# Last feed-forward block: the up product with its weights stationary and both halves of the input moving

## The chip, the cores and the metric

The kernel runs on one core of one Trainium2 chip. The metric is the device time of one execution in microseconds. The core has a matrix engine (PE in the rows, with its weight loads shown apart as PEld), a vector engine (DVE), a scalar engine (ACT), a general engine (POOL) and an engine that issues most of the DMAs (SP). They run at the same time and wait for one another through semaphores.

## The reference

Two transformer stacks run one after the other on 256 rows of 1024 numbers, in fp32. The change lies in the very last block, the feed-forward part of the second stack:

```python
D_FF_2 = 4 * D_MODEL          # 4096
...
    u = rms_norm_2(x, g_mlp_pre) @ w_up
    u = jnp.square(jax.nn.relu(u))
    x = x + rms_norm_2(u @ w_down, g_mlp_post)
    return x
```

Here x is 256 x 1024, w_up is 1024 x 4096 and w_down is 4096 x 1024. The gain g_mlp_pre can be multiplied into w_up, and the row factor 1/rms of the norm can be applied after the product, since it is one number per row of x.

## The kernel before, in words

**Precision by halves.** Every fp32 operand of a large product is split in two: a high half (`dense_high`, `xT_hi`, `hT_hi`), which is the value rounded to the reduced fp32 type of PE, and a low half (`dense_low`, `xT_lo`, `hT_lo`), which is the rest. A product is then three products: high x high, high x low and low x high (`three_products`, L1549 to L1551).

**Weights.** They come in units of 1 MB (128 partitions x 2048 numbers). For each unit ACT makes the high half (`make_high`, L486 with the gain, L479 without) and DVE the low half (`make_low`, L506 and L497), in that order. The up product `mu` has 16 units, two for each of its 8 slabs of 512 columns: part 0 holds the rows k = 0 to 3 of w_up in blocks of 128, part 1 the rows k = 4 to 7. The down product `md` has 16 units of two blocks of 128 rows each. There are four places for high halves, so that unit n + 4 can be made once unit n has been used (`consumed`).

**Up product.** Slab 0 is made by `split_first`, the slabs 1 to 7 by `split_use`. In both a 128 x 128 block of x (turned, so that its columns are rows of x) is the stationary operand and 512 columns of w_up move:

```python
for c in range(NT):                       # two blocks of 128 rows of x
    for kk in range(4):
        k = 4 * part + kk
        ins = three_products(G[2 * (s % 2) + c][:, 0:ph.width], xT_hi[:, k, c * P:(c + 1) * P],
                             xT_lo[:, k, c * P:(c + 1) * P], w_hi[:, at], w_lo[:, at],
                             k == 0, k == KD - 1)
```

So a slab is 2 x 8 x 3 = 48 products of 512 columns, and its result stands in two PSUM banks with rows of x on the partitions. ACT takes the relu with the row factor out of PSUM (`relu`, L1483), DVE squares it (`relu_squared`, L2992). The down product needs it turned, so PE makes eight transposes of 128 x 128 into the banks T0 and T1 (`squared_turn`, L1509) halfway through the next slab, the last eight after the first products of the down product (`last_squared`). From there ACT copies the high half (`hidden_high`, L1151) and DVE subtracts it for the low half (`hidden_low`, L2362).

**Order on ACT and DVE.** Each runs one list in order. For a slab s it is: the two units of slab s + 1 (after slab 7 the first two units of `md`), then the halves of slab s - 1, then relu or square of slab s. After the last slab both make the rest of `md`, unit by unit (`rest_high`, `rest_low`). POOL does nothing in this block.

**Down product** (`split_down`): 24 products of 512 columns for each unit; the last four units are done for one block of rows and then for the other.

## Time and profile before

| what | value |
|---|---|
| median of 3 runs | 1849.55 us (1849.3 to 1850.25) |
| the profiled execution, its time | 1849.51 us |
| the profiled execution, its span | 1847.9 us |
| slab 1 of the up product begins, the down product begins | 1670.7 us, 1753.2 us in the span |
| PE busy in the span | 99% |

The span is what the profile covers; the execution's own time is 1.6 us more. PE's granted clock is 1.00 of full speed (2.4 GHz) from 1640 to 1840 us. Durations of products in the rows overlap, since PE works on several at a time; what a product costs is the distance from its start to the start of the next.

### The profile page before, as it was taken

To read this page: it belongs to the slowest core of one execution; us is meant where nothing else is said; L and a number is where in the kernel's file an instruction comes from. 1 tells how busy PE (TensorE), PEld (TensorE's weight loads), DVE (VectorE), ACT (ScalarE), POOL (GpSimd) and SP (SyncE) were. 2 spreads that over 40 slices of the span, in tenths; PEclk is the share of its full clock that TensorE was granted. 3 is DMA by queue.
4 is the path that set the end of the run, shared out by engine and by line. 5 is a ranking of instruction groups with operands and counts; after the bars stand their busy time and mean duration, and the time that the engine had idled before them with its cause. 6 is when DMAs were issued, how large, how long until landed. Compare 5 with 4: busy or idle time off the path is not lost.

```text
span 1847.9 us, 25658 instructions
## 1 busy us (share of the span) xinstructions
PE 1832.0 (99%) x8824; PEld 1539.3 (83%) x8824; DVE 1385.4 (75%) x1564; ACT 1191.6 (64%) x1346; POOL 165.1 (9%) x187
## 2 busy tenths in 40 slices
PE   9999999999999999999999999999999999999998
PEld 8998888888888888888888888888888888878887
DVE  6666466646677888888888888888888997587653
ACT  5544365437765677777677777777777676666542
POOL 3000000004403510000000000000001321000000
PEclk9999999999999999999999999999999999999999
DMA  9555655554439999999999999999999973345450
GB/s 294 181 189 205 191 184 190 188 181 161 137 126 321 344 387 391 394 389 394 394 390 395 387 394 394 379 391 376 392 374 374 394 291 114 126 149 170 176 198 26
DMA packets 237399, 514.23 MB, mean 278 GB/s; under 512 B 15260, under 2 KB 55328, under 8 KB 237328
## 3 DMA queue, kind: packets, MB, share of 16 engines
q1 hardware_dynamic: 232304, 499.70, 75.1%
q0 software_dynamic: 4720, 12.56, 2.1%
q10 hardware_dynamic: 304, 1.05, 0.2%
q8 instruction: 41, 0.67, 0.1%
q14 instruction: 30, 0.25, 0.0%
HBM read 505.87 MB, written 7.39 MB: 278 GB/s over the span
## 4 chain that ended last, share of the span: by engine, by line
PE 95%; DVE 2%; ACT 1%; DMA 1%; issue 1%; SPq 0%; ACTq 0%; DVEq 0%
PE G L1549 24%; PE G L1551 24%; PE G L1550 24%; PE SM L1549 5%; PE SM L1551 5%; PE SM L1550 5%; PE T L1509 3%; PE T L1962 1%; DMA dense_raw<-in_a_w_in_dram 1%; DVE e_low L730 1%; PE SM L1737 1%; PE G L1828 1%; PE SM L1846 0%; PE SM L2106 0%; ACT e_high L722 0%
## 5 line engine op out<-in xcount | busy, mean ns | idle before, releaser
L730 DVE TENSOR_TENSOR e_low<-e_arrived,e_high 128x2048 fp32r<-128x2048 f32 (+1 forms) x346 | 759.3, 2248 | 98.6 <-ACT e_high L722 98.6
L722 ACT CAST e_high<-e_arrived 128x2048 fp32r<-128x2048 f32 x338 | 624.1, 1910 | 5.7 <-PE SM L1551 5.7
L1549 PE MATMUL G<-e_high,work_r 128*128 128x512 f32 x896 | 354.0, 395 | 1.2 <-DVE e_low L730 0.6
L1551 PE MATMUL G<-e_high,work_r 128*128 128x512 f32 x896 | 349.7, 390 | 0.0
L1550 PE MATMUL G<-e_low,work_r 128*128 128x512 f32 x896 | 349.0, 389 | 0.0
L1549 PE MATMUL G<-dense_high,xT_hi_all 128*128 128x512 f32 (+1 forms) x760 | 294.6, 388 | 1.5 <-ACT work_all L1135 0.7
L1551 PE MATMUL G<-dense_high,xT_lo_all 128*128 128x512 f32 (+1 forms) x760 | 283.5, 373 | 0.0
L1550 PE MATMUL G<-dense_low,xT_hi_all 128*128 128x512 f32 (+1 forms) x760 | 282.6, 372 | 0.0
L497 DVE TENSOR_TENSOR dense_low<-dense_raw,dense_high 128x2048 fp32r<-128x2048 f32 (+1 forms) x73 | 148.0, 2056 | 90.0 <-ACT dense_high L479 89.0
L1551 PEld LDWEIGHTS G<-e_high,work_r 128*128 128x128 f32 x896 | 168.2, 188 | 35.9
L1549 PEld LDWEIGHTS G<-e_high,work_r 128*128 128x128 f32 x896 | 168.3, 188 | 35.6 <-DVE e_low L730 1.5
L1550 PEld LDWEIGHTS G<-e_low,work_r 128*128 128x128 f32 x896 | 168.5, 188 | 33.5
L506 DVE SCALAR_TENSOR_TENSOR dense_low<-dense_raw,gains,dense_high 128x512 fp32r<-128x512 f32 x216 | 148.7, 753 | 49.6 <-ACT dense_high L486 49.5
L479 ACT CAST dense_high<-dense_raw 128x2048 fp32r<-128x2048 f32 (+1 forms) x73 | 123.1, 1723 | 83.3 <-PE G L1551 81.0
L1549 PE MATMUL SM<-e_high,work_r 128*128 128x512 f32 x448 | 176.0, 393 | 0.0
L1551 PE MATMUL SM<-e_high,work_r 128*128 128x512 f32 x448 | 174.7, 390 | 0.0
L1550 PE MATMUL SM<-e_low,work_r 128*128 128x512 f32 x448 | 174.4, 389 | 0.0
L1549 PEld LDWEIGHTS G<-dense_high,xT_hi_all 128*128 128x128 f32 x760 | 143.0, 188 | 21.1 <-issue 1.1
L1551 PEld LDWEIGHTS G<-dense_high,xT_lo_all 128*128 128x128 f32 x760 | 142.6, 188 | 21.0
L1550 PEld LDWEIGHTS G<-dense_low,xT_hi_all 128*128 128x128 f32 x760 | 143.2, 188 | 17.9
L1549 PE MATMUL G<-dense_high,hT_hi_all 128*128 128x512 f32 x376 | 147.7, 393 | 0.8 <-ACT work_all L1229 0.8
L1550 PE MATMUL G<-dense_low,hT_hi_all 128*128 128x512 f32 x376 | 146.4, 389 | 0.0
(384 smaller groups left out, 2055.5 us busy)
## 6 DMA issues: line engine op xcount, KB each, us to landing
e_arrived<-in_m_w_in_dram SPq DMA_DIRECT2D x448, 512.0 KB, 9.6
e_arrived<-in_m_w_out_dram SPq DMA_DIRECT2D x224, 512.0 KB, 9.6
dense_raw<-in_a_w_in_dram SPq DMA_DIRECT2D x32, 768.0 KB, 6.0
dense_raw<-in_f_w_in_dram SPq DMA_DIRECT2D x44, 512.0 KB, 4.6
dense_raw<-in_w_up_dram SPq DMA_DIRECT2D x16, 1024.0 KB, 5.1
dense_raw<-in_w_down_dram SPq DMA_DIRECT2D x16, 1024.0 KB, 4.8
dense_raw<-in_a_w_out_dram SPq DMA_DIRECT2D x12, 1024.0 KB, 4.9
dense_raw<-in_f_w_out_dram SPq DMA_DIRECT2D x11, 1024.0 KB, 4.8
```

The costliest lines, as they stand in the source:

```text
L479: ins = nc.scalar.copy(high_place(n)[:, 0:4 * w], unit_place(n, dense_raw)[:, 0:4 * w])
L497: ins = nc.vector.tensor_tensor(unit_place(n, dense_low)[:, 0:4 * w], unit_place(n, dense_raw)[:, 0:4 * w], high_place(n)[:, 0:4 * w].bitc ...
L506: ins = nc.vector.scalar_tensor_tensor(out=low, in0=raw, scalar=by[kk], in1=high.bitcast(F32), op0=ALU.mult, op1=ALU.subtract)
L722: nc.scalar.copy(e_hi_unit(n), e_raw(n, e_arrived)).then_inc(e_hi, 1)
L730: ins = nc.vector.tensor_tensor(e_raw(n, e_low)[:, at], e_raw(n, e_arrived)[:, at], e_hi_unit(n)[:, at].bitcast(F32), ALU.subtract)
L1509: ins = nc.tensor.transpose(T[par(g)][0:k, at:at + P], src, ident[:, :])
L1549: nc.tensor.matmul(bank, x_hi, w_hi, start=start, stop=False)
L1550: nc.tensor.matmul(bank, x_hi, w_lo, start=False, stop=False)
L1551: return nc.tensor.matmul(bank, x_lo, w_hi, start=False, stop=stop)
L1737: nc.tensor.matmul(SM[c][:, 0:GDIM], work[:, c, A_HALF + s * P:A_HALF + (s + 1) * P], work[:, c, s * GDIM:(s + 1) * GDIM], start=True, sto ...
L1828: nc.tensor.matmul(G[2 + u % 2][:, 0:nk], hT[0:AUG, HEADS + hd, q * P:(q + 1) * P], hT[0:AUG, hd, 0:nk], start=True, stop=True).then_inc(a ...
L1962: ins = nc.tensor.transpose(T[p % 2][:, n * P:n * P + CAP], e_hid[0:CAP, p % 2, n * P:(n + 1) * P], ident[0:CAP, 0:CAP])
```

## The change

- `x_halves_all` holds for each k the 256 columns of the high half of x and next to them the 256 of the low half. `split_first`, `high_turn` and `low_turn` are given this place for the `mu` phase; slab 0 is computed as before.
- From slab 1 on (`up_slab`) 128 columns of the weights are the stationary operand, in four chunks j for each slab. For each k the high half of the weights is multiplied with both halves of x in one product of 512 columns, and the low half of the weights with the high half of x in one of 256 columns. The result is already turned: partitions are columns of w_up. Four chunks take four banks: G2, G3, SM0, SM1 for odd slabs and T0, T1, G0, G1 for even ones.
- A bank now holds two sums of 256 columns side by side. ACT copies the right one to SBUF (`copy_side`), DVE adds the left one to it (`sum_chunk`), POOL takes the relu, multiplies with the row factor and, in odd chunks, squares; in even chunks ACT squares. ACT then writes the high half (`square_chunk`) and DVE the low half (`lower_chunk`), both during the next slab.
- The row factor must now lie along the free dimension. DVE puts it on a diagonal, PE multiplies that with ones once (`first_squared`), and ACT copies the result.
- The transposes of slabs 1 to 7 are gone; those of slab 0 stay. The down product waits for `mu.done` and, chunk by chunk, for `tc[0]` (`up_ready`).
- `post_gain2` lies elsewhere; its DMA is the same.

```diff
+            pool.wait_ge(side_ready, 3)
+            for m in range(4 * (mu.slabs - 1)):
+                pool.wait_ge(mu.done, 2 + m + 1)
+                row = up_sum[:, m % 8, :]
+                steps.then(nc.gpsimd.tensor_scalar(row, row, 0.0, 1.0, ALU.max, ALU.mult))
+                if m % 2:
+                    steps.then(nc.gpsimd.tensor_tensor(row, row, rstd_row, ALU.mult))
+                    nc.gpsimd.tensor_tensor(row, row, row, ALU.mult).then_inc(relu2_ready, 1)
+                else:
+                    nc.gpsimd.tensor_tensor(row, row, rstd_row, ALU.mult).then_inc(relu2_ready, 1)
...
-            for s in range(mu.slabs):
-                if s:
-                    make_slab(make_high, act, mu, s + 1, md)
-                for c in range(NT):
-                    if s:
-                        hidden_high(turned2, base + 2 * (s - 1) + c, s - 1, c, 4)
-                for c in range(NT):
-                    relu(s, c)
...
+            def copy_side(m):
+
+                s, j = 1 + m // 4, m % 4
+                bank = ((G[2], G[3], SM[0], SM[1]) if s % 2 else (T[0], T[1], G[0], G[1]))[j]
+                act.wait_ge(mu.full, 2 + m + 1)
+                if m >= 2:
+                    act.wait_ge(mu.done, 2 + m - 1)
+                nc.scalar.copy(up_side[:, m % 2, :], bank[:, S:2 * S]).then_inc(side_ready, 1)
+
+            def square_chunk(m):
+
+                act.wait_ge(relu2_ready, 2 + m + 1)
+                if m % 2 == 0:
+                    steps.then(nc.scalar.activation(up_sum[:, m % 8, :], up_sum[:, m % 8, :], ACT.Square))
+                nc.scalar.copy(hT_hi[:, 4 + m, :], up_sum[:, m % 8, :]).then_inc(split_copied, 1)
...
+            for s in range(1, mu.slabs):
+                make_slab(make_high, act, mu, s + 1, md)
+                if s == 1:
+                    for c in range(NT):
+                        hidden_high(turned2, base + c, 0, c, 4)
+                    act.wait_ge(side_ready, 2)
+                    nc.scalar.copy(rstd_row, G[0][:, 0:S]).then_inc(side_ready, 1)
+                for j in range(4):
+                    m = 4 * (s - 1) + j
+                    copy_side(m)
+                    if m >= 4:
+                        square_chunk(m - 4)
+            for m in range(4 * (mu.slabs - 2), 4 * (mu.slabs - 1)):
+                square_chunk(m)
             rest_high(md)
...
+                    for j in range(4):
+                        if part == 0 and s == 2:
+                            pe.wait_ge(tc[j % 2], base // 2 + 1)
+                            pe.wait_ge(mu.done, 2)
+                            pe.wait_ge(side_ready, 3)
+                        elif part == 0 and s > 2:
+                            pe.wait_ge(mu.done, 2 + 4 * (s - 3) + j + 1)
+                        for kk in range(4):
+                            k = 4 * part + kk
+                            at = slice(kk * BANK + j * P, kk * BANK + (j + 1) * P)
+                            both = lambda stop: nc.tensor.matmul(banks[j][:, :], w_hi[:, at], x_halves_all[:, 2 * k * S:2 * (k + 1) * S],
+                                                                 start=(k == 0), stop=stop)
+                            if k < KD - 1:
+                                both(False)
+                            ins = nc.tensor.matmul(banks[j][:, 0:S], w_lo[:, at], mu_hi[:, k, :], start=False, stop=False)
+                            if k == KD - 1:
+                                ins = both(True)
+                        if part:
+                            ins.then_inc(mu.full, 1)
...
+            def first_squared():
+
+                slab_before(squared_turn, 1, base)
+                pe.wait_ge(side_ready, 1)
+                nc.tensor.matmul(G[0][:, 0:S], ones[:, :], rstd_diag, start=True, stop=True).then_inc(side_ready, 1)
...
+            def up_ready(k):
+                if k == 0:
+                    for c in range(NT):
+                        pe.wait_ge(tc[c], base // 2 + 1)
+                elif k >= 4:
+                    pe.wait_ge(tc[0], base // 2 + 1 + (k - 4) + 1)
...
+            def sum_chunk(m):
+
+                s, j = 1 + m // 4, m % 4
+                bank = ((G[2], G[3], SM[0], SM[1]) if s % 2 else (T[0], T[1], G[0], G[1]))[j]
+                dve.wait_ge(side_ready, 3 + m + 1)
+                V.tensor_tensor(up_sum[:, m % 8, :], bank[:, 0:S], up_side[:, m % 2, :], ALU.add).then_inc(mu.done, 1)
+
+            def lower_chunk(m):
+
+                high_parts[0] += 1
+                dve.wait_ge(split_copied, high_parts[0])
+                V.tensor_tensor(hT_lo[:, 4 + m, :], up_sum[:, m % 8, :], hT_hi[:, 4 + m, :].bitcast(F32), ALU.subtract
+                                ).then_inc(tc[0], 1)
...
+            for s in range(1, mu.slabs):
+                make_slab(make_low, dve, mu, s + 1, md)
...
+                for j in range(4):
+                    m = 4 * (s - 1) + j
+                    sum_chunk(m)
+                    if m >= 4:
+                        lower_chunk(m - 4)
+            for m in range(4 * (mu.slabs - 2), 4 * (mu.slabs - 1)):
+                lower_chunk(m)
             rest_low(md)
```

Three places show how the lists of the engines change. The line numbers of the changed kernel differ from those of the kernel before; buffer names carry a number here.

On PE, halfway through a slab of the kernel before: the end of part 0, the eight transposes, the first product of part 1.

```order
L1549 MATMUL G3<-dense_high_56,xT_hi_all_67 128x512
L1550 MATMUL G3<-dense_low_55,xT_hi_all_67 128x512
L1551 MATMUL G3<-dense_high_56,xT_lo_all_57 128x512
L1509 MATMUL T0<-ident,xn_all 128x128 x4
L1509 MATMUL T1<-ident,xn_all 128x128 x4
L1549 MATMUL G2<-dense_high_56,xT_hi_all_67 128x512
```

The same place in slab 2 of the changed kernel: the last pair of part 0 (bank G1), and the first chunk of part 1 (bank T0).

```order
L2275 MATMUL G1<-x_halves_all_58,dense_high_56 128x512
L2279 MATMUL G1<-x_halves_all_58,dense_low_55 128x256
L2275 MATMUL T0<-x_halves_all_58,dense_high_56 128x512
L2279 MATMUL T0<-x_halves_all_58,dense_low_55 128x256
L2275 MATMUL T0<-x_halves_all_58,dense_high_56 128x512
L2279 MATMUL T0<-x_halves_all_58,dense_low_55 128x256
L2275 MATMUL T0<-x_halves_all_58,dense_high_56 128x512
L2279 MATMUL T0<-x_halves_all_58,dense_low_55 128x256 x2
L2275 MATMUL T0<-x_halves_all_58,dense_high_56 128x512
```

Threes of 512 columns have become pairs of 512 and 256 columns, 32 pairs for a slab, and the transposes are gone.

On ACT, one slab of the kernel before (the units of the next slab, the halves of the slab before, the relu):

```order
L486 ACTIVATE dense_high_56<-dense_raw_54,gains 128x512 x8
L1151 CAST hT_hi_all_65<-T0 128x4x128
L1151 CAST hT_hi_all_65<-T1 128x4x128
L1483 ACTIVATE xn_all<-G0,stats 128x512
L1483 ACTIVATE xn_all<-G1,stats 128x512
```

The same stretch of the changed kernel (`xT_all` holds `up_side`, `xn_all` holds `up_sum`):

```order
L492 ACTIVATE dense_high_56<-dense_raw_54,gains 128x512 x8
L1505 COPY xT_all_67<-G2 128x256
L1511 ACTIVATE xn_all<-xn_all 128x256
L1512 CAST hT_hi_all_66<-xn_all 128x256
L1505 COPY xT_all_67<-G3 128x256
L1512 CAST hT_hi_all_66<-xn_all 128x256
L1505 COPY xT_all_67<-SM0 128x256
L1511 ACTIVATE xn_all<-xn_all 128x256
L1512 CAST hT_hi_all_66<-xn_all 128x256
L1505 COPY xT_all_67<-SM1 128x256
L1512 CAST hT_hi_all_66<-xn_all 128x256
```

Four operations behind the eight on the weights have become ten, and those on the slab before now stand between the copies of the slab at hand. On DVE the four operations behind the eight of `make_low` have become eight in the same way: `sum_chunk` and `lower_chunk` by turns.

POOL's list ended with the two memsets below. In the changed kernel 70 operations follow, five for two chunks; the first five:

```order
L1043 MEMSET hT_all_65 2x6144
L1045 MEMSET hT_all_65 66x2048
L1050 TENSOR_SCALAR xn_all<-xn_all 128x256
L1055 TENSOR_TENSOR xn_all<-xn_all,xT_all_67 128x256
L1050 TENSOR_SCALAR xn_all<-xn_all 128x256
L1052 TENSOR_TENSOR xn_all<-xn_all,xT_all_67 128x256
L1053 TENSOR_TENSOR xn_all<-xn_all 128x256
```

These operations took no place on any engine before; ACT and DVE wait for each chunk's last one.

## Rows read from the trace of the kernel before

**Rows 1.** The page: busy time of each engine, and the chain that ended last.

```profile
PE 1832.0 (99%) x8824; PEld 1539.3 (83%) x8824; DVE 1385.4 (75%) x1564; ACT 1191.6 (64%) x1346; POOL 165.1 (9%) x187
...
PE 95%; DVE 2%; ACT 1%; DMA 1%; issue 1%; SPq 0%; ACTq 0%; DVEq 0%
```

**Rows 2.** Windows view, half slab 2 and half slab 3: stretch, length, busy by engine.

```profile
1688.73:1700.51 11.78, 11.78 (x59) 9.83 (x58) 7.97 (x13) 7.36 (x13) 0.00 (x0) 1.00 0.55 179
```

**Rows 3.** Timeline of PE: start, busy us; transposes of two slabs and the products behind.

```profile
1676.16 1.03 PE L1509 MATMUL T<-ident,xn_all 128*128 128x128 f32 x8
1676.95 0.48 PE L1549 MATMUL G<-dense_high,xT_hi_all 128*128 128x512 f32 x1
...
1687.94 1.03 PE L1509 MATMUL T<-ident,xn_all 128*128 128x128 f32 x8
1688.73 0.48 PE L1549 MATMUL G<-dense_high,xT_hi_all 128*128 128x512 f32 x1
```

**Rows 4.** Timeline of ACT and DVE in the down product; in brackets the wait.

```profile
1770.70 1.91 ACT L479 CAST dense_high<-dense_raw 128x2048 fp32r<-128x2048 f32 x1 [3.52 <-PE G L1551]
...
1772.64 2.29 DVE L497 TENSOR_TENSOR dense_low<-dense_raw,dense_high 128x2048 fp32r<-128x2048 f32 x1 [3.14 <-ACT dense_high L479]
1778.08 2.29 DVE L497 TENSOR_TENSOR dense_low<-dense_raw,dense_high 128x2048 fp32r<-128x2048 f32 x1 [3.15 <-ACT dense_high L479]
```

**Rows 5.** Timeline of PE at 424 us: products of 256 columns between products of 512.

```profile
424.41 0.39 PE L1551 MATMUL G<-dense_high,xT_lo_all 128*128 128x512 f32 x1
424.63 0.28 PE L1794 MATMUL SM<-xT_hi_all,gate_parts_all 128*128 128x256 f32 x1
...
424.99 0.29 PE L1794 MATMUL SM<-xT_lo_all,gate_parts_all 128*128 128x256 f32 x1
425.12 0.40 PE L1549 MATMUL G<-dense_high,xT_hi_all 128*128 128x512 f32 x1
425.36 0.40 PE L1550 MATMUL G<-dense_low,xT_hi_all 128*128 128x512 f32 x1
...
428.68 0.40 PE L1549 MATMUL G<-dense_high,xT_hi_all 128*128 128x512 f32 x1
```

**Rows 6.** The same pattern at 1540 us: its first and its last product of 512.

```profile
1540.23 0.40 PE L1549 MATMUL G<-e_high,xT_hi_all 128*128 128x512 f32 x1
...
1543.74 0.39 PE L1549 MATMUL G<-dense_high,xT_hi_all 128*128 128x512 f32 x1
```

**Rows 7.** Timeline of PE: two full fp32 products; then their group by shape.

```profile
467.49 0.59 PE L1828 MATMUL G<-hT_all 66*128 66x256 f32 x2
...
L1828 PE MATMUL G<-hT_all 66*128 66x256 f32 x32 | 9.5, 379 | 0.0
```

**Rows 8.** Groups by shape, ACT and DVE: count, busy us and mean ns of one.

```profile
L1252 ACT COPY turned_all<-T 128x256 f32<-128x256 f32 x16 | 6.0, 374 | 9.9 <-PE T L1509 9.8
L1151 ACT CAST hT_hi_all<-T 128x256 fp32r<-128x256 f32 x22 | 7.1, 375 | 6.2 <-PE T L1509 6.2
L1414 ACT ACTIVATE xn_all<-work_all 128x128 f32<-128x128 f32 x8 | 2.4, 304 | 0.0
L2362 DVE TENSOR_TENSOR work_r<-T,hT_hi_all 128x256 fp32r<-128x256 f32 x22 | 8.2, 415 | 2.4 <-ACT hT_hi_all L1151 2.4
```

**Rows 9.** Timeline of ACT, then DVE: both units of one slab, merged.

```profile
1695.07 5.01 ACT L486 ACTIVATE dense_high<-dense_raw,gains 128x512 fp32r<-128x512 f32 x8
...
1697.66 5.39 DVE L506 SCALAR_TENSOR_TENSOR dense_low<-dense_raw,gains,dense_high 128x512 fp32r<-128x512 f32 x8 [1.76 <-ACT dense_high L486]
```

**Rows 10.** Groups by shape on POOL: count, busy us and mean ns of one.

```profile
L931 POOL TENSOR_TENSOR work_all<-work_all,stats 128x512 f32<-128x512 f32 x8 | 8.8, 1095 | 0.6
L923 POOL TENSOR_SCALAR stats<-stats 128x8 f32<-128x8 f32 x8 | 1.6, 198 | 432.8 <-DVE stats L2559 432.8
L877 POOL TENSOR_SCALAR_AFFINE_SELECT causal<-causal 128x256 f32<-128x256 f32 x1 | 0.4, 398 | 0.1
```

**Rows 11.** Timeline of DVE and POOL: four low halves with and without POOL beside them.

```profile
446.46 3.56 DVE L506 SCALAR_TENSOR_TENSOR dense_low<-dense_raw,gains,dense_high 128x512 fp32r<-128x512 f32 x4 [1.53 <-ACT dense_high L486]
448.04 1.43 POOL L931 TENSOR_TENSOR work_all<-work_all,stats 128x512 f32<-128x512 f32 x1
...
473.93 2.74 DVE L506 SCALAR_TENSOR_TENSOR dense_low<-dense_raw,gains,dense_high 128x512 fp32r<-128x512 f32 x4 [1.01 <-ACT dense_high L486]
476.81 1.05 POOL L931 TENSOR_TENSOR work_all<-work_all,stats 128x512 f32<-128x512 f32 x1
```

More of the change, by code:

```diff
@@ L246, in build @@
         xT_lo_all = place(KD * S, 12 * UNIT, "xT_lo_all", F32R)
+        x_halves_all = place(2 * KD * S, 12 * UNIT, "x_halves_all", F32R)
         turned_all = place(4 * S, 13 * UNIT, "turned_all", F32)
@@ L318, in build @@
         post_gain1 = work[:, 0, PROJ:PROJ + D]
-        post_gain2 = ring[:, 6 * SLAB + KD * S:6 * SLAB + KD * S + D]
+        post_gain2 = xT_all[:, 0:D]
+        mu_halves = x_halves_all[:, :].rearrange("p (k w s) -> p k w s", k=KD, w=2)
+        mu_hi, mu_lo = mu_halves[:, :, 0, :], mu_halves[:, :, 1, :]
+        rstd_diag, rstd_row = xT_all[:, D:D + S], xT_all[:, D + S:D + 2 * S]
+        up_side = xT_all[:, D + 2 * S:D + 4 * S].rearrange("p (b s) -> p b s", b=2)
+        up_sum = xn_all[:, :].rearrange("p (b s) -> p b s", b=8)
         def slot(j, memory=ring):
@@ L441, in consumed @@
             elif u % 2:
-                eng.wait_ge(ph.full, 2 * (u // 2 + 1))
+                eng.wait_ge(ph.full, 2 + 4 * (u // 2) if ph is mu else 2 * (u // 2 + 1))
             else:
@@ L1493, in _, with relu @@
-            for c in range(NT):
-                hidden_high(turned2, base + 2 * (mu.slabs - 1) + c, mu.slabs - 1, c, 4)
+            def relu(c):
+                act.wait_ge(mu.full, c + 1)
+                act.wait_ge(rstd_ready, 10 + c + 1)
+                nc.scalar.activation(xn[:, c, 0:BANK], G[c][:, :], ACT.Relu, scale=rstd[:, c:c + 1]).then_inc(mu.done, 1)
+            def copy_side(m):
[5 more added lines that the diff above has]
+                nc.scalar.copy(up_side[:, m % 2, :], bank[:, S:2 * S]).then_inc(side_ready, 1)
@@ L2217, in second_tile2, with up_banks, up_slab @@
                 keep_busy(SM[0], 8)
-            split_first(mu, tc, base, second_tile2, late=1)
+            def up_banks(s):
+                return (G[2], G[3], SM[0], SM[1]) if s % 2 else (T[0], T[1], G[0], G[1])
+            def up_slab(s, between):
+                banks = up_banks(s)
+                for part in range(2):
+                    n = mu.first + 2 * s + part
+                    split_ready(n)
+                    w_hi, w_lo = high_place(n), low_place(n)
+                    for j in range(4):
[17 more added lines that the diff above has]
+                            ins.then_inc(mu.full, 1)
+                    if part == 0:
+                        ins.then_inc(mu.half_used, 1)
+                        between()
@@ L2225, in last_squared, with last_free @@
-            def last_squared():
-                pe.wait_ge(mu.done, 2 * mu.slabs)
-                slab_before(squared_turn, mu.slabs, base)
-            split_down(md, *hidden_parts, chunk_ready(base, 4, tc), last=4, free=mu.slabs % 2, turns=last_squared)
+                up_slab(s, first_squared if s == 1 else lambda: None)
+            pe.wait_ge(mu.done, 2 + 4 * (mu.slabs - 2))
+            def last_free():
+                pe.wait_ge(mu.done, 2 + 4 * (mu.slabs - 2) + 2)
+            def up_ready(k):
[4 more added lines that the diff above has]
+                    pe.wait_ge(tc[0], base // 2 + 1 + (k - 4) + 1)
@@ L2232, in _ @@
+            split_down(md, *hidden_parts, up_ready, last=4, free=0, turns=last_free)
         @block.vector
@@ L2284, in norm_rstd, with low_turn @@
                 norm_scale(c)
-            def low_turn(tc, c, gc, between=None):
+            def low_turn(tc, c, gc, between=None, xT_hi=xT_hi, xT_lo=xT_lo):
                 for j in range(2):
```

49 lines of the change are left out of this document (18 added, 31 removed).

## The prediction, made blind

> **What bounds the kernel now.** I read the page first: PE is busy 99% of the span and holds 95% of the chain that ended last [rows 1]. "Busy" counts overlapping durations, so it says only that PE hardly ever waits. Next the windows view of one slab of the up product: in 11.78 us PE is busy throughout, DVE 7.97 us and ACT 7.36 us, POOL not at all [rows 2]. The reader is to see that in this block only work taken from PE shortens the time, and that the other engines have 3.8, 4.4 and 11.8 us for each slab to take over what PE gives up. Then the timeline of PE for the prices. From one group of transposes to the next it is 11.78 us (1676.16 to 1687.94) [rows 3]. The price of a product of 512 columns follows from the down product, where DVE waits for ACT, which waits for PE, once in each unit: the units are 5.44 us apart and hold 24 products [rows 4], so 0.2267 us each. A slab of 48 is then 10.88 us, and a group of eight transposes costs the rest, 0.90 us: 0.79 us lie between its start and that of the product behind it [rows 3], the rest in longer steps of the products after it.
>
> **What PE gives up and what it takes on.** Before, from slab 1 to the end of the transposes in the down product: 7 x 11.78 + 0.90 = 83.36 us, with eight groups of transposes in it. After: one group (slab 0's), one product for the row factor, and 7 x 32 pairs of 512 and 256 columns. The columns are as many as before (32 x 768 = 48 x 512); there are 16 products more for each slab, each with its own weight load.
>
> The price of a pair is what the sum hangs on. The trace has products of 256 columns in the same reduced fp32, four between every three of 512 [rows 5, 6]. One following another starts 0.12 us later (424.63 to 424.99 holds three). Three such cycles take 3.56 us at 424 us (425.12 to 428.68) [rows 5] and 3.51 us at 1540 us [rows 6]. Less the three products at 0.2267 us, a product of 256 costs 0.1267 and 0.1225 us there, and a pair 0.3534 and 0.3492 us. I take the mean, 0.3513 us. The lower bound is both at their undisturbed distances, 0.2267 + 0.120 = 0.347 us. The upper bound is the dearest changeover seen: 0.13 us from the last 256 to the first 512 (424.99 to 425.12), and 0.24 us from there to the next (to 425.36) [rows 5], 0.37 us, if that is the price of each changeover when every product is one.
>
> So a slab takes 32 x 0.3513 = 11.24 us, seven take 78.69 us. The row factor's product is full fp32, 256 columns wide. Two of those take 0.59 us together, and one lasts 0.379 us in the mean [rows 7], so the second begins 0.21 us after the first: I add 0.22 us, with 0 to 0.4 as bounds. Sum after: 78.69 + 0.90 + 0.22 = 79.81 us. PE alone gains **3.55 us**; with the bounds of the pair 4.5 us, and at the upper end a loss of 0.6 us.
>
> **What moves to the other engines.** For each slab from the second on ACT gives up two casts and two relus and gets four copies, four casts and two squares of 256 columns: 0.37 us each for copy and cast, and about 0.4 us for a square (an estimate: 0.30 us at half the columns [rows 8]), 3.8 us. With the eight operations on the weights, 5.01 us [rows 9], that is 8.8 us of 11.24. DVE gets four sums and four low halves at 0.42 us [rows 8] behind its eight on the weights, 5.39 us [rows 9]: 8.7 us. POOL gets four operations with one input and six with two, 256 columns wide. With two inputs it took 1.05 us for 512 columns when nothing was beside it [rows 11], and an operation on 8 columns takes 0.20 us [rows 10], so 0.62 us for 256. With one input 0.40 us at this width is the nearest row [rows 10], of another operation. That is 5.3 us, some 6 with the hand-overs between dependent steps. By these sums no engine is full, and the extra sums cost nothing as long as PE covers them.
>
> But POOL and DVE disturb each other. Four low halves on DVE take 2.74 us alone, and 3.56 us when POOL multiplies beside them, while POOL's operation takes 1.43 instead of 1.05 us [rows 11]: 0.82 us that DVE stood still for 512 columns of two inputs, so 0.41 us for 256. The Trainium skill ("SBUF — State Buffer", section "Who interferes with whom") says that a DVE instruction with two SBUF inputs and a GpSimd one that reads SBUF take the same port by turns, whoever starts first holding it for the whole instruction. These rows agree. By that rule every one of POOL's operations beside a low half is paid for by DVE.
>
> **The ring that this makes.** In the changed lists ACT makes the high halves of the next slab's weights, DVE follows with the low halves and only then sums the slab at hand; ACT's third copy waits for DVE's first sum, and ACT's next weights come behind its fourth copy. Once round: DVE may start 2.5 us after ACT (one of two units) and needs 5.39 us; then one sum 0.42, and on ACT copy 0.37, square 0.4, cast 0.37, copy 0.37, cast 0.37 us. That is 10.2 us plus what POOL takes from DVE meanwhile. POOL begins with the first sum and has some 6 us to do; 4.4 us later (1.9 on ACT, 2.5 for the first unit) DVE is on the weights again, so about three operations fall beside them: 3 x 0.41 = 1.2 us. The ring takes 11.4 us, PE's slab 11.24. Bounds: nothing taken, 10.2 us, where PE leads; and all ten, 6 x 0.41 + 4 x 0.2 = 3.3 us, 13.5 us.
>
> What is late when the ring is slower than PE? The weights first: the first unit of the next slab is ready about 2.5 + 2.7 + 1.2 = 6.4 us after ACT begins with it, and ACT begins some 1.2 us into a slab, so 3.6 us are spare. At 0.2 us a round over five rounds nothing is used up. The down product is nearer: its third unit is wanted 10.9 us after the up product ends (two units of 5.44 us), and stands on ACT and DVE behind the last four chunks. Those need POOL's 6 us, which begin when it is done with the slab before, about 1 us after the end with the lateness above; then a cast of 0.37, the high half, 1.91, and the low half, 2.29 us [rows 4]: about 11.6 us after the up product's end. I put 0.5 us of waiting there, with 0 and 3 as bounds. It is not lost elsewhere: the units after it need 2.29 us of every 5.44.
>
> The waits added on PE have cover. Banks of slab s are freed by sums that are due a slab earlier; the bank of the down product's second block by slab 7's second sum, 2.7 us (12 products) into the first unit. POOL's new work stands behind its last memsets, with nothing behind it. The DMA of the last gain only changes its place.
>
> **Sum.** -3.55 + 0.5 = -3.0 us on the profiled execution's 1849.51 us, which is as good as the median of 1849.55: **1846.5 us**. A measurement of this kernel can tell about 0.2%, 3.7 us, from no change.
>
> **The rivals.**
> 1. *The pairs are cheaper, faster by 4 to 7 us.* For it: 0.12 us is what a 256 takes behind another, so 0.347 us, and no wait at the end: -4.5 us, 1845.0. The Trainium skill ("TensorE: Matmul & The Clock Gate", section "Back-to-back issue gap") gives N/2.4 + 2.5 ns, 109 ns for 256 columns; with the trace's 0.2267 us beside it a pair would be 0.336 us and the time about 1842.5 us. Against that: the trace's 512 is 11 ns above its formula, and no 256 in a row of them came at 0.109.
> 2. *The gain is eaten, 1848 to 1853 us.* Every changeover costs what the dearest one did, 0.37 us: +0.6 us, 1850.2; or the ring runs 0.6 us late a round, and the third unit of the down product comes 3 us late: 1849. For it: the ring's length is within 0.2 us of PE's slab; against it: the changeovers at 1540 us are cheaper.
> 3. *Slower: POOL's reads hold DVE up in every round.* If all ten of POOL's operations fall beside low halves, the ring takes 13.5 us, 2.3 us more than PE's slab; 3.6 us are spare, so of five rounds' 11.5 us PE waits some 8 us, and about 3 more for the down product: 1846.0 + 11 = 1857 us. It decides from 0.7 us a round, 1.8 us of POOL's time. For it: both engines' lists are within 2.5 us of full, so neither has much time off. Against it: DVE has nothing to do for 2 us or more of each round, while it waits for ACT's first unit, and POOL starts just before.
>
> **How the numbers follow.** Forecast case (pair 0.347 to 0.358, at most 1 us of waiting, 1845 to 1848): 48%. Rival 1 beyond it: 14%, of which 3 for the page's gap. Rival 2: 23%. Rival 3: 15%. The forecast case lies to two fifths below 1845.85, which with rival 1 makes 33% faster by over 0.2%; slower needs 1853.2, most of rival 3, 13%; the same is the rest, 54%. The range leaves out the cheapest pairs and the upper half of rival 3: 1844 to 1854 us.
>
> **What would show it.** Right: products on `x_halves_all` in pairs 0.35 us apart, slabs of 11.2 us, no idle time of PE ahead of a slab's first product, a wait under 1 us ahead of the down product's third unit, and four low halves stretched beyond 2.74 us wherever POOL is busy. Wrong: PE waiting for `dense_low` within the up product (rival 3), for `mu.done`, or pairs at 0.36 us and more (rival 2), or at 0.34 (rival 1). The prediction falls with the price of a pair (0.01 us of it is 2.2 us in all), and with POOL's operations: at twice the time that I give them, ACT waits for them instead and the ring breaks.

## The result, and the profile after

The changed kernel takes 1855.28 us (median of 8 runs, 1854.71 to 1855.65) against 1849.41 us before (8 runs, 1848.88 to 1850.25): a ratio of 1.0031, 95% interval 1.0022 to 1.0041. It is slower by 0.3%. The forecast was 1846.5 us, and the range 1844 to 1854 us does not hold the result.

The page of the changed kernel (busy time of each engine; the chain that ended last), which answers to [rows 1]:

```profile
PE 1830.6 (99%) x8882; PEld 1540.7 (83%) x8882; DVE 1397.5 (75%) x1594; ACT 1199.0 (65%) x1389; POOL 241.6 (13%) x257
...
PE 90%; POOL 4%; DVE 3%; ACT 1%; issue 1%; ACTq 0%; DVEq 0%; POOLq 0%
```

PE is busy 1.4 us less than before, but POOL now holds 4% of the chain, where it held nothing. The windows view of one slab, from half slab 2 to half slab 3, answers to [rows 2] (stretch, length, busy time of PE, PEld, DVE, ACT, POOL, clock, DMA):

```profile
1689.06:1700.33 11.27, 11.27 (x67) 9.80 (x65) 9.61 (x17) 7.55 (x18) 10.78 (x11) 1.00 0.59 186
```

A slab takes 11.27 us instead of 11.78, PE never stops in it, and POOL is busy 10.78 us of it. The waits of PE from 1700 us to the end show one wait that did not exist before (engine, line, releaser; us in total, times, longest), and the timeline of PE shows where, with what was running before it:

```profile
PE G L1584 <- DVE dense_low L503: 6.5, 1, 6.5
```

```profile
1761.71 0.39 PE L1586 MATMUL G<-dense_high,work_r 128*128 128x512 f32 x1
1768.55 0.80 PE L1584 MATMUL G<-dense_high,hT_hi_all 128*128 128x512 f32 x1 [6.46 <-DVE dense_low L503]
```

This is the first product of the down product's third unit. The timeline of POOL leads back to the cause: one round in the middle of the up product, parts of the round of slab 6, and the last four chunks behind the end of the up product at 1751.05 us.

```profile
1723.38 1.50 POOL L1050 TENSOR_SCALAR xn_all<-xn_all 128x256 f32<-128x256 f32 x1
1724.97 1.06 POOL L1055 TENSOR_TENSOR xn_all<-xn_all,xT_all 128x256 f32<-128x256 f32 x1
...
1735.01 1.50 POOL L1050 TENSOR_SCALAR xn_all<-xn_all 128x256 f32<-128x256 f32 x1
...
1741.26 1.23 POOL L1050 TENSOR_SCALAR xn_all<-xn_all 128x256 f32<-128x256 f32 x1
...
1744.80 2.89 POOL L1052 TENSOR_TENSOR xn_all<-xn_all,xT_all 128x256 f32<-128x256 f32 x1
1747.76 2.54 POOL L1053 TENSOR_TENSOR xn_all<-xn_all 128x256 f32<-128x256 f32 x1
...
1754.36 0.61 POOL L1053 TENSOR_TENSOR xn_all<-xn_all 128x256 f32<-128x256 f32 x1
1754.94 1.07 POOL L1050 TENSOR_SCALAR xn_all<-xn_all 128x256 f32<-128x256 f32 x1
1756.09 0.74 POOL L1055 TENSOR_TENSOR xn_all<-xn_all,xT_all 128x256 f32<-128x256 f32 x1
1756.80 1.07 POOL L1050 TENSOR_SCALAR xn_all<-xn_all 128x256 f32<-128x256 f32 x1
1757.95 0.83 POOL L1052 TENSOR_TENSOR xn_all<-xn_all,xT_all 128x256 f32<-128x256 f32 x1
1758.85 0.61 POOL L1053 TENSOR_TENSOR xn_all<-xn_all 128x256 f32<-128x256 f32 x1
1759.43 1.07 POOL L1050 TENSOR_SCALAR xn_all<-xn_all 128x256 f32<-128x256 f32 x1
...
1763.32 0.61 POOL L1053 TENSOR_TENSOR xn_all<-xn_all 128x256 f32<-128x256 f32 x1
```

After its first operation in the up product, at 1683.75 us, no row of POOL has a wait in brackets: it works without a pause. One operation with one input, the relu, takes 1.07 us when nothing is beside it, more than any operation with two inputs (0.61 to 0.83 us). Two chunks take 4.49 us (1754.94 to 1759.43), so a slab 9.0 us; beside DVE the same round lasts 11.63 us (1723.38 to 1735.01), 0.36 us more than PE's slab. The round of slab 6 lasts 13.68 us (1741.26 to 1754.94): two of its operations, of 2.89 and 2.54 us, run while DVE makes the low halves of the down product's first two units. So POOL is still at slab 6 when the up product ends, begins with the last four chunks 3.89 us after that end, and has the last one done at 1763.93 us, 12.88 us after it. ACT and DVE come to the third unit only then (timelines of ACT and DVE):

```profile
1763.97 0.41 ACT L1512 CAST hT_hi_all<-xn_all 128x256 fp32r<-128x256 f32 x1 [1.76 <-POOL xn_all L1053]
1764.28 7.29 ACT L485 CAST dense_high<-dense_raw 128x2048 fp32r<-128x2048 f32 x4
```

```profile
1733.82 7.00 DVE L512 SCALAR_TENSOR_TENSOR dense_low<-dense_raw,gains,dense_high 128x512 fp32r<-128x512 f32 x8 [1.65 <-ACT dense_high L492]
...
1744.79 5.04 DVE L503 TENSOR_TENSOR dense_low<-dense_raw,dense_high 128x2048 fp32r<-128x2048 f32 x2 [1.01 <-ACT dense_high L485]
...
1766.21 8.90 DVE L503 TENSOR_TENSOR dense_low<-dense_raw,dense_high 128x2048 fp32r<-128x2048 f32 x4 [1.38 <-ACT dense_high L485]
```

The wait has an aftermath. The windows of the down product show the granted clock, the third figure from the right: 0.50 (1.2 GHz) in the stretch in which PE starts again, 1.00 (2.4 GHz) from 1775 us on.

```profile
1765.00:1770.00 5.00, 1.45 (x3) 1.16 (x4) 3.79 (x2) 5.00 (x4) 0.00 (x0) 0.50 0.27 112
1770.00:1775.00 5.00, 5.00 (x20) 4.02 (x19) 5.00 (x3) 1.57 (x1) 0.00 (x0) 0.82 0.00 0
1775.00:1780.00 5.00, 5.00 (x24) 4.14 (x23) 2.26 (x2) 1.91 (x1) 0.00 (x0) 1.00 0.58 199
```

**The account of the two profiled executions** (1849.51 and 1854.71 us, 5.20 us apart). From the first product of slab 1 to the first of the down product, with the last transposes, it was 82.51 + 0.90 = 83.41 us and is 80.23 us (1670.82 to 1751.05): -3.18. The third unit should begin one product, 0.23 us, after the last of the second unit (1761.71), so at 1761.94, 10.89 us after 1751.05, and begins at 1768.55: +6.61. From the first product of the down product to the last of the program it is 95.09 us; before, without the transposes, 86.82. Less the 6.61 this leaves +1.66, in the stretch with the lower clock. Slab 1 begins 0.11 us later. The sum is +5.20 us. The medians are 5.87 us apart, since this profiled execution is the fastest of its eight.

### The profile page after: what moved, and what is told of

Same layout as the page of the kernel before. It is cut to its first block, busy times and chain, and to the rows that moved or that the text cites. A ratio compares the mean times of both kernels' runs of the same rounds, so it can differ in the third digit from the quotient of the medians.

```text
span 1853.1 us, 25912 instructions
## 1 busy us (share of the span) xinstructions
PE 1830.6 (99%) x8882; PEld 1540.7 (83%) x8882; DVE 1397.5 (75%) x1594; ACT 1199.0 (65%) x1389; POOL 241.6 (13%) x257
## 3 DMA queue, kind: packets, MB, share of 16 engines
q10 hardware_dynamic: 304, 1.05, 0.2%
## 4 chain that ended last, share of the span: by engine, by line
PE 90%; POOL 4%; DVE 3%; ACT 1%; issue 1%; ACTq 0%; DVEq 0%; POOLq 0%
PE G L1584 23%; PE G L1586 22%; PE G L1585 22%; PE SM L1584 5%; PE SM L1586 5%; PE SM L1585 5%; PE T L1544 3%; POOL xn_all L1050 2%; PE T L1997 1%; POOL xn_all L1052 1%; POOL xn_all L1053 1%; DVE dense_low L512 1%; POOL xn_all L1055 1%; DVE e_low L736 1%; PE SM L1772 1%
## 5 line engine op out<-in xcount | busy, mean ns | idle before, releaser
L1584 PE MATMUL G<-dense_high,xT_hi_all 128*128 128x512 f32 (+1 forms) x632 | 243.7, 386 | 1.5 <-ACT work_all L1151 0.7
L1586 PE MATMUL G<-dense_high,xT_lo_all 128*128 128x512 f32 (+1 forms) x632 | 233.5, 369 | 0.0
L1585 PE MATMUL G<-dense_low,xT_hi_all 128*128 128x512 f32 (+1 forms) x632 | 232.7, 368 | 0.0
L512 DVE SCALAR_TENSOR_TENSOR dense_low<-dense_raw,gains,dense_high 128x512 fp32r<-128x512 f32 x216 | 157.2, 790 | 49.5 <-ACT dense_high L492 49.4
L492 ACT ACTIVATE dense_high<-dense_raw,gains 128x512 fp32r<-128x512 f32 x216 | 137.3, 714 | 12.8 <-PE G L1586 12.8
L1586 PEld LDWEIGHTS G<-dense_high,xT_lo_all 128*128 128x128 f32 x632 | 118.6, 188 | 16.0
L1584 PEld LDWEIGHTS G<-dense_high,xT_hi_all 128*128 128x128 f32 x632 | 119.0, 188 | 15.5 <-issue 1.2
```

What stands on the lines that cost most here:

```text
L492: ins = nc.scalar.mul(high_place(n)[:, at], unit_place(n, dense_raw)[:, at], by[kk])
L512: ins = nc.vector.scalar_tensor_tensor(out=low, in0=raw, scalar=by[kk], in1=high.bitcast(F32), op0=ALU.mult, op1=ALU.subtract)
L1584: nc.tensor.matmul(bank, x_hi, w_hi, start=start, stop=False)
L1585: nc.tensor.matmul(bank, x_hi, w_lo, start=False, stop=False)
L1586: return nc.tensor.matmul(bank, x_lo, w_hi, start=False, stop=stop)
```

## The experiments

**Theory A:** POOL's list is longer than a slab of PE, so POOL falls behind; the last four chunks, and in the lists of ACT and DVE the third unit of the down product behind them, come late. **Theory B**, rival 3 of the prediction: what costs the time is that POOL and DVE disturb each other, which makes DVE's low halves of the weights slow. Profiled executions differ by up to 1.4 us in when slab 1 begins (1669.84 to 1671.20 us in the runs below); where less than that matters I compare stretches, slab 1 to the down product and the down product to the last product.

**1. The two units ahead of the chunks.**

```diff
-            for m in range(4 * (mu.slabs - 2), 4 * (mu.slabs - 1)):
-                square_chunk(m)
-            rest_high(md)
+            for u in range(2, 4):
+                make_high(act, md.first + u)
+            for m in range(4 * (mu.slabs - 2), 4 * (mu.slabs - 1)):
+                square_chunk(m)
+            for u in range(4, md.units):
+                make_high(act, md.first + u)
```

DVE's list is changed in the same way.

> Theory A (POOL's list is too long, 9 us a slab without disturbance and 11.6 us beside DVE, so its last chunks come 12.9 us after the up product; the third and fourth unit of the down product stand behind these chunks on ACT and DVE, though no product needs these chunks before the fifteenth unit): with the two units ahead of the chunks nothing waits any more, and the 6.5 us and the slower clock behind them go: 1846.6 us, within 0.7. Theory B (what counts is that DVE's low halves of the weights are slow beside POOL, whatever the order): POOL is still at work when the third unit's low half is made, which then takes 4 to 5 us instead of 2.3, and 1 to 3 us of waiting are left, with part of the clock's loss: 1848 to 1851 us.

Measured: 1846.21 us, 0.9982 of the kernel before (0.9973 to 0.9991). PE has no wait from slab 1 to the end; the two stretches are 80.22 and 86.82 us. The timelines of DVE and POOL of this version:

```profile
1733.83 7.00 DVE L512 SCALAR_TENSOR_TENSOR dense_low<-dense_raw,gains,dense_high 128x512 fp32r<-128x512 f32 x8 [1.65 <-ACT dense_high L492]
...
1757.26 5.03 DVE L503 TENSOR_TENSOR dense_low<-dense_raw,dense_high 128x2048 fp32r<-128x2048 f32 x2 [1.39 <-ACT dense_high L485]
```

```profile
1757.95 2.19 POOL L1052 TENSOR_TENSOR xn_all<-xn_all,xT_all 128x256 f32<-128x256 f32 x1
1760.22 2.54 POOL L1053 TENSOR_TENSOR xn_all<-xn_all 128x256 f32<-128x256 f32 x1
...
1766.81 0.61 POOL L1053 TENSOR_TENSOR xn_all<-xn_all 128x256 f32<-128x256 f32 x1
```

The low halves are as slow as in the changed kernel and POOL is later still (last chunk 16.4 us after the up product), yet nothing waits: the third unit's low half, the first of the two, is done by about 1759.8 us (half of the 5.03 us, an estimate), and it is wanted at 1761.9. The order alone turned POOL's lateness into time. The disturbance is there too, but the two low halves pay only a small part of it (5.03 us instead of twice 2.29 [rows 4]); POOL's operations pay the larger part, 2.19 and 2.54 us instead of 0.83 and 0.61.

**2. POOL without the relu.**

```diff
-                steps.then(nc.gpsimd.tensor_scalar(row, row, 0.0, 1.0, ALU.max, ALU.mult))
```

> The relu is left out: POOL's four operations with one input a slab (1.07 us each undisturbed) are gone, its six with two inputs stay. Theory A: POOL has 4.4 us a slab to do, is idle part of each round, has the last chunk done within 6 us of the up product's end, and the third unit is in time: 1846.6 us, within 0.7. Theory B: the six with two inputs are the ones that read most, DVE's low halves of a slab still take near 7 us, and at least half of the wait stays: 1849 to 1853 us.

Measured: 1846.32 us (0.9982, 0.9973 to 0.9991), stretches of 80.22 and 86.82 us, no wait. The timelines of DVE and POOL:

```profile
1732.25 5.39 DVE L512 SCALAR_TENSOR_TENSOR dense_low<-dense_raw,gains,dense_high 128x512 fp32r<-128x512 f32 x8 [1.88 <-ACT dense_high L492]
```

```profile
1738.05 0.85 POOL L1054 TENSOR_TENSOR xn_all<-xn_all,xT_all 128x256 f32<-128x256 f32 x1 [6.38 <-DVE xn_all L3081]
```

POOL now waits 6.38 us for the next chunk, and the low halves are back at 5.39 us, as before the change [rows 9]. With POOL this short its work falls into the time in which DVE makes sums, not weights. So the disturbance itself came from POOL's length.

**3. POOL works, but nobody waits for it.**

```diff
-                row = up_sum[:, m % 8, :]
+                row = rstd_diag
...
-                act.wait_ge(relu2_ready, 2 + m + 1)
+                act.wait_ge(mu.done, 2 + m + 1)
```

> POOL does the same ten operations a slab at the same moments, but on a row that nobody uses; ACT waits for DVE's sum alone. Relu, row factor and every second square are thereby left out of the result. Theory A: DVE's low halves are as slow as before (7.0 us a slab, rounds of 11.6 us), but the third unit no longer waits for POOL: wait under 0.5 us, 1846.6 to 1847.5 us. Theory B: the slow low halves alone cost it: PE waits 3 us or more, 1850 us or more.

Measured: 1846.26 us (0.9983, 0.9974 to 0.9992), stretches of 80.23 and 86.82 us. Two rows of DVE's timeline in the up product:

```profile
1721.29 7.00 DVE L512 SCALAR_TENSOR_TENSOR dense_low<-dense_raw,gains,dense_high 128x512 fp32r<-128x512 f32 x8 [1.66 <-ACT dense_high L492]
...
1732.93 7.00 DVE L512 SCALAR_TENSOR_TENSOR dense_low<-dense_raw,gains,dense_high 128x512 fp32r<-128x512 f32 x8 [1.67 <-ACT dense_high L492]
```

The low halves are slowed down as much as in the changed kernel, and it costs PE nothing. With runs 1 and 3 theory B falls as it was put: the slow low halves alone make no wait. They do make the round. Here nobody waits for POOL, and DVE still begins with a slab's low halves only every 11.64 us (1721.29 to 1732.93), as in the changed kernel. So the ring of ACT and DVE, with DVE slowed down beside POOL, is by itself some 0.36 us longer than PE's slab, without the length of POOL's list.

**4. PE kept at work during the wait.**

```diff
                 for u in range(ph.units - last):
+                    if ph is md and u == 2:
+                        for _ in range(56):
+                            nc.tensor.transpose(T[0][:, 0:P], ident[:, :], ident[:, :])
                     split_ready(ph.first + u)
```

> The wait stays, but PE fills it with 56 transposes of a constant into the free bank T0, ahead of the third unit of the down product. If what the change lost beyond the 6.5 us of waiting and the 3.2 us that PE gained is the granted clock behind the wait (0.50 and 0.82 in the two stretches of 5 us that follow its start), the clock stays at 1.00 and 1.5 to 1.7 us come back: 1853.0 to 1853.2 us. If the rest comes from later waits or from the products themselves: 1854.7 us, as the changed kernel.

Measured: 1853.00 us (1.0019, 1.0010 to 1.0028). The timeline of PE:

```profile
1760.95 6.28 PE L1657 MATMUL T<-ident 128*128 128x128 f32 x56
1767.62 0.50 PE L1584 MATMUL G<-dense_high,hT_hi_all 128*128 128x512 f32 x1 [0.39 <-DVE dense_low L503]
```

The third unit begins as late as before (6.67 us), but the granted clock stays at 1.00, and the stretch from the down product to the last product takes 93.62 instead of 95.09 us: 1.47 of the 1.66 us come back, although the third unit begins 0.06 us later than in the changed kernel. So most of that term is the clock behind the wait.

**5 and 6. A shorter relu.** In the first version the multiplication by 1 is left out, in the second the relu covers half the columns.

```diff
-                steps.then(nc.gpsimd.tensor_scalar(row, row, 0.0, 1.0, ALU.max, ALU.mult))
+                steps.then(nc.gpsimd.tensor_scalar(row, row, 0.0, None, ALU.max))
...
+                steps.then(nc.gpsimd.tensor_scalar(row[:, 0:P], row[:, 0:P], 0.0, 1.0, ALU.max, ALU.mult))
```

> POOL's operation with one input does the maximum with 0 alone, without the multiplication by 1 behind it; the result is the same. If what costs its 1.07 us are the two steps for each element, it falls to about 0.6 us, POOL has 7 us a slab to do instead of 9 (undisturbed), and by theory A most of the wait goes: 1846.5 to 1848.5 us. If it costs what a pass over 256 columns costs, whatever is done in it, nothing changes: 1854.7 us.

> As the changed kernel, but POOL's operation with one input does 128 of the 256 columns; for the other half the relu is left out. If its price goes by columns (0.20 us at 8 columns, 1.07 at 256), it takes 0.6 us, POOL has 7.2 us a slab, and by theory A it ends with the slab it works on and the wait falls under 1 us: 1846.3 to 1847.5 us. If the price is one for the instruction, 1854.7 us as before. A wait of 3 us or more in spite of a shorter operation would speak for theory B, since the six operations with two inputs are still there.

Measured: 1852.86 us (1.0020, 1.0011 to 1.0029) and 1847.57 us (0.9990, 0.9981 to 0.9999). POOL's timeline from slab 6 on, for the first and for the second:

```profile
1740.90 0.95 POOL L1050 TENSOR_SCALAR xn_all<-xn_all 128x256 f32<-128x256 f32 x1 [1.63 <-DVE xn_all L3082]
...
1757.52 0.84 POOL L1050 TENSOR_SCALAR xn_all<-xn_all 128x256 f32<-128x256 f32 x1
...
1760.89 0.68 POOL L1053 TENSOR_TENSOR xn_all<-xn_all 128x256 f32<-128x256 f32 x1
```

```profile
1739.99 0.75 POOL L1050 TENSOR_SCALAR xn_all<-xn_all 128x128 f32<-128x128 f32 x1 [2.96 <-DVE xn_all L3082]
...
1755.04 0.64 POOL L1050 TENSOR_SCALAR xn_all<-xn_all 128x128 f32<-128x128 f32 x1
...
1758.07 0.67 POOL L1053 TENSOR_TENSOR xn_all<-xn_all 128x256 f32<-128x256 f32 x1
```

The price goes mostly by columns (0.64 us for 128, 1.07 for 256), and the second step has 0.2 us of it; for the first version neither of my two answers was right, 0.84 us lies between. The result is a line with three points:

| version | relu, us | last four chunks begin after the up product's end, us | last chunk done after it, us | third unit late by, us |
|---|---|---|---|---|
| changed kernel | 1.07 | 3.89 | 12.88 | 6.61 |
| one step | 0.84 | 2.66 | 10.72 | 4.44 |
| half the columns | 0.64 | 0.25 | 7.81 | 1.56 |

The difference of the last two columns is 6.27, 6.28 and 6.25 us. Every microsecond by which the last chunk is done later than 6.3 us after the end is one of waiting, as the 10.89 us of two units, less a cast, a high half and a low half, let one expect. The second was to wait less than 1 us and waits 1.56: its last four chunks take 7.56 us, where I had put 7.2, and even 7.2 from 0.25 us on would have been 1.2 us too late.

These two runs also correct theory A. POOL is no longer at work throughout: ahead of slab 6 it waits 1.63 and 2.96 us for DVE's sum (rows above), and as long ahead of slab 5, yet the round between the two still takes 11.72 and 11.40 us, longer than PE's slab. And in the changed kernel itself ACT waits for DVE and PE between 1690 and 1745 us, never for POOL; the longest of its waits there:

```profile
ACT xT_all L1505 <- DVE xn_all L3082: 13.5, 5, 3.4
```

The length of POOL's list sets how long the last four chunks take (8.99, 8.06 and 7.56 us); when they begin depends on the ring of ACT and DVE and on the round of slab 6, which takes 13.68, 12.61 and 11.19 us.

**7. Products ordered by width**, on the version with the two units first. Within four k the four products of 512 columns stand together, then the four of 256; in part 1 the other way round; `one` makes one product, of the low half of the weights or of the high half.

```diff
...
-                            if k < KD - 1:
-                                both(False)
-                            ins = nc.tensor.matmul(banks[j][:, 0:S], w_lo[:, at], mu_hi[:, k, :], start=False, stop=False)
-                            if k == KD - 1:
-                                ins = both(True)
...
+                        for low in (part == 1, part == 0):
+                            for kk in range(4):
+                                ins = one(kk, low)
```

> As the version with the two units first (1846.2 us), but within each group of four k the four products of 512 columns come one after the other, and then the four of 256, the other way round in the second part: 3 changeovers of width in 16 products instead of 15. If changeovers cost what the pair takes over 0.347 us (0.352 measured, so 0.005 us a pair, 1.2 us in all), most of it comes back: 1845.1 to 1845.5 us. If the price of a product doesn't depend on its neighbour: 1846.2 us.

Measured: 1845.90 us (0.9981, 0.9972 to 0.9990). The stretch from slab 1 to the down product takes 79.85 us instead of 80.22: 0.37 us, a third of the 1.2 us that I had put for all changeovers. The timeline of PE in the up product:

```profile
1717.55 0.63 PE L2279 MATMUL G<-x_halves_all,dense_low 128*128 128x256 f32 x4
1718.02 1.09 PE L2280 MATMUL G<-x_halves_all,dense_high 128*128 128x512 f32 x4
1718.95 0.64 PE L2279 MATMUL G<-x_halves_all,dense_low 128*128 128x256 f32 x4
```

Four of 256 take 0.47 us, four of 512 then 0.93: 0.350 us a pair, against 0.352 when they alternate (11.27 / 32). The changeover matters, but little.

**8 and 9. No POOL.** DVE makes relu and square in one operation, the row factor is applied squared in the last norm, and the two units stand first; the second version is also ordered by width. The core of the change: two places on DVE, and the product that PE no longer makes:

```diff
+            def relu_square(m):
+                dve.wait_ge(mu.done, 2 + m + 1)
+                row = up_sum[:, m % 8, :]
+                V.scalar_tensor_tensor(out=row, in0=row, scalar=0.0, in1=row, op0=ALU.max, op1=ALU.mult).then_inc(relu2_ready, 1)
...
+                    V.tensor_scalar(var, ss[:, c:c + 1], row_r4[:, c:c + 1], EPS, ALU.mult, ALU.add).then_inc(variance_ready, 1)
...
-                nc.tensor.matmul(G[0][:, 0:S], ones[:, :], rstd_diag, start=True, stop=True).then_inc(side_ready, 1)
```

> POOL does nothing: DVE makes relu and square of a chunk in one operation behind the sum, ACT's square goes, the row factor is taken out of the up product and applied squared in the last norm, the one fp32 product goes, and the two units of the down product stand ahead of the last chunks. DVE then has 5.4 us for the weights and twelve operations of 0.33 to 0.42 us for each slab, 9.4 to 10.4 us of PE's 11.27, undisturbed. Theory A: no wait, and PE saves the 0.3 to 0.5 us of the product for the row factor: 1845.6 to 1846.0 us, the fastest so far. Against it: DVE's list is the longest of all versions; if its round goes beyond 11.27 us, PE waits for low halves within the up product and the time is 1848 us or more.

> The version without POOL, with the products of a group of four k ordered by width. The first gave 1845.76 us, with 79.79 us from slab 1 to the down product; the order by width took 0.38 us from that stretch (80.23 to 79.85). If the two add up: 79.4 us for the stretch and 1845.4 us. If DVE's longer list then holds up PE, a wait on low halves appears and the time is 1846 us or more.

Measured: 1845.76 us (0.9980, 0.9971 to 0.9989) and 1845.61 us (0.9982, 0.9973 to 0.9991). No wait of PE in either; the stretch to the down product is 79.80 and 79.43 us, so the product for the row factor costs 0.42 us and the two savings add up; the times of the two versions can't be told apart. DVE's row has its 5.39 us back:

```profile
1731.18 5.39 DVE L512 SCALAR_TENSOR_TENSOR dense_low<-dense_raw,gains,dense_high 128x512 fp32r<-128x512 f32 x8 [1.68 <-ACT dense_high L492]
```

**10. Relu twice**, on the version with the two units first.

```diff
                 steps.then(nc.gpsimd.tensor_scalar(row, row, 0.0, 1.0, ALU.max, ALU.mult))
+                steps.then(nc.gpsimd.tensor_scalar(row, row, 0.0, 1.0, ALU.max, ALU.mult))
```

> The version with the two units first, but POOL makes each relu twice; the result is the same. POOL has 13 us a slab undisturbed, more than PE's slab of 11.27. Theory A: POOL now falls behind by 4 us and more with each slab, ACT comes to wait for it ahead of the next slab's weights, and PE waits for low halves within the up product, which it did in no run so far; with some 10 us that the lists are ahead, 10 to 20 us are lost: 1856 to 1868 us. If ACT and DVE are far enough ahead to hide POOL whatever it takes (the two units first being the whole cure): 1846 to 1849 us.

Measured: 1875.67 us (1.0145, 1.0129 to 1.0160). The waits of PE from 1664 us on, and two windows:

```profile
PE G L1588 <- DVE dense_low L503: 7.4, 2, 4.9
PE G L2279 <- DVE dense_low L512: 7.2, 2, 3.8
PE T L2279 <- DVE dense_low L512: 1.2, 1, 1.2
...
```

```profile
1707.00:1719.00 12.00, 9.73 (x56) 8.22 (x54) 6.19 (x13) 6.41 (x13) 11.34 (x12) 1.00 0.58 187
1719.00:1731.00 12.00, 10.88 (x47) 9.41 (x48) 7.54 (x14) 5.08 (x14) 11.34 (x12) 0.72 0.23 91
```

PE waits within the up product (L2279), 8.4 us, and 7.4 us in the down product, and the granted clock is 0.72 in the second window. The two stretches, 95.26 and 98.15 us, are 15.04 and 11.33 us longer than in run 1, which is more than I expected and more than the waits; that the rest is the lower clock, no run shows. POOL's rounds now last 15.4 us, and ACT does wait for it (its waits from 1690 to 1765 us):

```profile
ACT hT_hi_all L1513 <- POOL xn_all L1054: 17.5, 9, 2.7
...
ACT xn_all L1512 <- POOL xn_all L1056: 5.8, 5, 1.2
```

The order of run 1 is a cure only as long as POOL keeps up with PE nearly: 0.36 us of lateness a slab is hidden, a whole relu more is not.

## Why the prediction was wrong

**PE's gain: right in kind, 0.37 us too large.** Taken 3.55, measured 3.18 us. A pair costs 0.3523 us against 0.3513 taken (67.64 us for the six slabs from 1683.41 to 1751.05, 192 pairs). The product for the row factor costs 0.42 us (run 8) against 0.22, just above the upper bound of 0.4.

**POOL's price: the step that failed.** The sum gave POOL 5.3 to 6 us a slab, with 0.40 us, "the nearest row [rows 10], of another operation", for the operations with one input. They take 1.07 us, and POOL's slab is 9.0 us undisturbed. The two-input ones were put nearly right: 0.62 taken, 0.61 to 0.83 measured. And the sum put nothing for what POOL itself loses beside DVE, though [rows 11] show 1.43 us instead of 1.05: its rounds beside DVE last 11.63 us, and that of slab 6, 13.68 us. The trace of before did hold a row of the right operation and width, in the groups by shape on POOL, which the prediction did not use:

```profile
L998 POOL TENSOR_SCALAR work_r<-work_all,stats 128x256 fp32r<-128x256 f32 x1 | 3.9, 3851 | 6.2 <-DMA work_all<-last_slots 6.2
```

It is 3.85 us long, and DVE makes low halves of 128 x 2048 beside it, so it was no price to take as it stands, but it was the upper bound that the sum lacked. With 9 us instead of 6, the prediction's own words about POOL ("at twice the time that I give them, ACT waits for them instead and the ring breaks") would have been near enough to weigh.

Of one-input operations the Trainium skill ("GPSIMD Engine Reference", section "4.1 Engine selection") says that they run on GpSimd at roughly line rate, and only two-input ones about half as fast as on DVE. This kernel shows the opposite order: 1.07 us for one input with two steps, 0.84 with one step, 0.61 to 0.83 for two inputs at the same 256 columns.

**The wait at the third unit: right in place, mis-sized.** The prediction named it, with 0.5 us and 3 us as the upper bound. Its parts: POOL begins with the last four chunks 3.9 us after the up product's end, not 1, and needs 9.0 us for them, not 6; the other parts (cast, high half, low half) were right. So the two errors are of the same size. Of the 3.9 us, POOL was 1.5 behind when it began with slab 6, near the 1 us forecast, and lost 2.4 more in the round of slab 6. That the order made this lateness a wait is shown by run 1; that the wait follows the last chunk, and that a shorter list shortens it, by runs 2, 5 and 6.

**The clock behind the wait: missing in the sum.** 1.66 us in the profile, of which run 4 gave back 1.47.

**The ring: right.** DVE's low halves are stretched by 1.6 us a round (7.00 against 5.39; 1.2 was put), the round lasts 11.63 us (11.4 was put), and PE never waits within the up product, since the lists are ahead by more than the six rounds use up. Run 3 shows the ring by itself, at 11.64 us a round with nobody waiting for POOL. The Trainium skill's rule of the shared port ("SBUF — State Buffer", section "Who interferes with whom") is borne out, with both sides paying: in run 1 POOL's 0.83 and 0.61 us became 2.19 and 2.54 us beside low halves of 128 x 2048.

**The rivals.** Rival 3 had the right sign and the right engine; its mechanism (DVE held up in every round until PE starves in the up product) did not happen, and run 3 shows that DVE's slow low halves alone cost PE nothing. PE starved there only in run 10, where POOL had 4 us more to do for each slab, and then because ACT waited for POOL. What happened is the wait of rival 2 at more than twice its bound. What stays open is 0.19 us of the 1.66, and why the profiled execution of the changed kernel is 0.57 us below its median.

## What to carry to other kernels

Moving work to an idle engine is priced by that engine's own rows of the same operation at the same width; where there is none, the bound is the dearest row in sight, not the nearest in shape. Then add up that engine's whole list for one period of the bottleneck, with what its operations lose beside the other engines. A round just above the period is harmless until the end; there the lateness is paid at once, and with it the last round of the list (here 3.9 and 9.0 us, of which the two units at hand covered 6.3). Look there at what stands behind the late work in the lists of the other engines without needing it: here two units of weights, moved ahead of four chunks, turned 1.0031 into 0.9982 of the time before.

## What the runs showed of the hardware that was not expected

- On POOL an fp32 operation with one input and two steps costs 1.07 us for 128 x 256, with one step 0.84 us (run 5), at 128 columns 0.64 us (run 6); a multiplication of two rows costs 0.74 to 0.83 us, a row with itself 0.61 us.
- A wait of PE of 6.5 us was followed by a granted clock of 0.50 and 0.82 in two stretches of 5 us and cost 1.66 us more. One of 4.3 us (run 5) was followed by 0.66 in one stretch of 5 us and cost 1.76 us (93.02 us from the down product to the last product, less 86.82 and 4.44). One of 1.4 us (run 6) left the clock at 1.00 and cost 0.13 us.
- A changeover between products of 512 and 256 columns costs little: alternating pairs take 0.352 us, grouped ones 0.350 us.
